# Order of the transposed probabilities and the gate piece within a step of attention

## What was changed

In each step the transposes of unit n-2 stand directly behind the scores of unit n, and the piece stands third. Nothing else differs: the same instructions on every engine, and the same waits in front of each.

```diff
             for n in range(NU + 3):
                 if n < NU:
                     scores(n)
+                if 2 <= n <= NU + 1:
+                    probs_turned(n - 2)
                 if n in PIECE_STEP:
                     piece(PIECE_STEP.index(n))
-                if 2 <= n <= NU + 1:
-                    probs_turned(n - 2)
                 if n >= 3:
                     values(n - 3)
```

## The program it belongs to

```python
def sink_attention(q, k, v, valid, sinks):
    s = jnp.einsum('...qkgd,...skd->...kgqs', q, k) * (SWA_HD ** -0.5)
    s = jnp.where(valid, s, -jnp.inf)
    sink = jnp.broadcast_to(sinks..., s.shape[:-1] + (1,))
    p = jax.nn.softmax(jnp.concatenate([s, sink], axis=-1), axis=-1)[..., :-1]
    return jnp.einsum('...kgqs,...skd->...qkgd', p, v)

def mem_attention(q, mk, mv):
    s = jnp.einsum('bthd,bshd->bhts', q, mk) * (XA_HD ** -0.5)
    return jnp.einsum('bhts,bshd->bthd', jax.nn.softmax(s, axis=-1), mv)

merged = gates[0] * (branches[0] @ w_branch[0])     # gates = sigmoid(x @ w_gate)
```

## The kernel as it stood

| what | value |
|---|---|
| time, median of 3 runs (lowest to highest) | 1163.86 us (1163.76 to 1166.18) |
| the profiled execution: its own time, its span | 1166.63 us, 1164.8 us |
| TensorE matmuls busy | 1137.5 us, 98% |
| TensorE weight loads busy | 1015.6 us, 87% |
| VectorE busy | 616.6 us, 53% |
| ScalarE busy | 450.8 us, 39% |
| GpSimd busy | 145.6 us, 12% |
| mean share of the 16 DMA engines, queue 1 | 28.0% |
| share of TensorE in the chain that ended last | 80% |

### Profiler output for the unedited kernel

How to read it: one execution, slowest core, us unless ns; L and a number is a source line. 1 busy time by engine, 2 the same in 40 slices (tenths; PEclk the granted TensorE clock), 3 DMA queues, 4 the chain that set the end, 5 groups by cost and what they waited for, 6 DMA issues and landing times.

```text
span 1164.8 us, 17950 instructions
## 1 busy us (share of the span) xinstructions
PE 1137.5 (98%) x7217; PEld 1015.6 (87%) x7217; DVE 616.6 (53%) x958; ACT 450.8 (39%) x857; POOL 145.6 (12%) x101
## 2 busy tenths in 40 slices
PE   8999998999998999999999999999999999999997
PEld 8999986676668888899999988998899899889975
DVE  3765447332376455543343236446696278348647
ACT  4453455314464454632122133231365136315620
POOL 3233214121441122210000001000000000000000
PEclk9999999999999999999999999999999999999999
DMA  6223232007262332232212261123122322322132
GB/s 229 73 74 111 80 102 22 19 1 217 69 229 89 109 100 78 87 118 82 81 54 81 87 220 37 37 72 124 58 73 73 109 73 73 108 73 74 55 127 91
DMA packets 53515, 106.78 MB, mean 92 GB/s; under 512 B 10910, under 2 KB 31942, under 8 KB 52294
## 3 DMA queue, kind: packets, MB, share of 16 engines
q1 hardware_dynamic: 53446, 105.81, 28.0%
HBM read 99.32 MB, written 7.40 MB: 92 GB/s over the span
## 4 chain that ended last, share of the span: by engine, by line
PE 80%; DVE 3%; ACT 1%; issue 1%; DMA 0%; DVEq 0%
PE psum L740 26%; PE psum L1184 24%; PE psum L1303 13%; PE psum L878 3%; PE psum L857 3%; PE psum L836 2%; PE psum L1084 1%; PE psum L1101 1%; PE psum L860 1%; PE psum L1063 1%; PE psum L1047 1%; PE psum L884 1%; PE psum L1108 1%; DMA work<-memT 0%; DVE arena L1520 0%
## 5 line engine op out<-in xcount | busy, mean ns | idle before, releaser
L1603 DVE TENSOR_TENSOR w_low<-raw,w_high 128x1024 fp32r<-128x1024 f32 (+2 forms) x56 | 75.9, 1356 | 94.3 <-ACT w_high L2175 93.9
L2175 ACT CAST w_high<-raw 128x1024 fp32r<-128x1024 f32 (+2 forms) x56 | 64.7, 1156 | 128.7 <-PE psum L1184 103.8
L1184 PE MATMUL psum<-w_high,hid_low 128*128 128x512 f32 x280 | 109.0, 389 | 0.0
L1184 PE MATMUL psum<-w_high,hid_high 128*128 128x512 f32 x280 | 109.0, 389 | 0.0
L1184 PE MATMUL psum<-w_low,hid_high 128*128 128x512 f32 x280 | 108.9, 389 | 0.0
L740 PE MATMUL psum<-x_high,w_high 128*128 128x320 f32 x368 | 86.8, 310 | 1.4 <-DVE w_low L1603 1.4
L740 PE MATMUL psum<-x_high,w_low 128*128 128x320 f32 x368 | 86.5, 309 | 0.0
L740 PE MATMUL psum<-x_low,w_high 128*128 128x320 f32 x368 | 86.5, 309 | 0.0
L740 PE MATMUL psum<-xa_high,wa_high 128*128 128x320 f32 x320 | 74.8, 315 | 2.2 <-DVE xa_low L1379 2.2
L740 PE MATMUL psum<-xa_high,wa_low 128*128 128x320 f32 x320 | 73.5, 311 | 0.0
L740 PE MATMUL psum<-xa_low,wa_high 128*128 128x320 f32 x320 | 73.3, 311 | 0.0
(11 more groups left out here) (379 smaller groups left out, 2700.3 us busy)
## 6 DMA issues: line engine op xcount, KB each, us to landing
raw<-w_tiles SPq DMA_DIRECT2D x60, 512.0 KB, 3.5
raw<-w_mix SPq DMA_DIRECT2D x15, 768.0 KB, 4.3
ring<-w_h SPq DMA_DIRECT2D x18, 512.0 KB, 3.6
ring<-w_piece SPq DMA_DIRECT2D x24, 256.0 KB, 2.7
pair_raw<-w_tiles SPq DMA_DIRECT2D x12, 512.0 KB, 4.4
work<-cmkT SPq DMA_DIRECT2D x8, 512.0 KB, 4.1
work<-cmv SPq DMA_DIRECT2D x8, 512.0 KB, 5.4
mem_w<-w_mem SPq DMA_DIRECT2D x11, 256.0 KB, 2.7
```

Of the source, the lines that this page charges most:

```text
L1184: mm = pe.matmul(column_quads(ps[bank][:, :]), act[part][:, k, tok(t)], column_quads(weights[weight])[:, :, kk * P:(kk + 1) * P], start=st ...
L1603: dve.tensor_tensor(w_low[slot][:, 0:width], raw[slot][:, 0:width], w_high[slot][:, 0:width], ALU.subtract).then_inc(sem("low_out"), 1)
L2175: act.copy(w_high[slot][:, 0:width], raw[slot][:, 0:width]).then_inc(sem("high_out"), 1)
```

## Forecast, written ahead of the run

It took TensorE as the limit, busy 142.12 of 143 us where the change acts. Losses of 9.1 + 1.3 + 2.1 = 12.5 us gave a forecast of 1176.4 us, range 1169.5 to 1181.5 us.

## On the chip

New time over old: 1.0105, so slower.

With the transposes ahead of the piece the kernel took 1177.70 us (median of 4 runs, 1177.36 to 1179.01), against 1165.02 us before on the same chips. The ratio is 1.0105 with a 95% interval of 1.009 to 1.012: the change makes the kernel slower, by about 12.2 us (10.5 to 14.0).

The account below looks back on a forecast made before the run.

Parts of the forecast that it names:

- The mechanism: After steps without a piece, transposes wait for bank ps4, whose ScalarE copy stands behind the exponentials of unit n-1.
- middle term: In the steps behind one without a piece, transposes wait about 1.5 us (window) or 0.75 us (memory), 9.1 us together.
- start term: In step 2, transposes wait for the first probabilities; today's 3 us wait behind absorbs most, leaving 1.3 us.
- this step's scores: ScalarE's exponentials of unit n-1, ahead of the bank's copy, were said to start only after these and VectorE's maximum.
- The end: At the end of attention, the bank's copy stands behind a 2.3 us cast the last piece no longer covers: 2.1 us.
- The way to the other side: In steps with pieces, ScalarE and VectorE, served earlier, run ahead and meet every transpose in time: about 1163 us.
- nothing is given back: The matmuls that follow run back to back, so none of the 12.5 us lost is recovered.

## Review

### Why the prediction was right

The forecast was 1176.4 us in a range of 1169.5 to 1181.5; measured were 1177.7 us, and a loss of 12.2 us against a forecast 12.5. The mechanism was the one forecast. That the sum came within 0.3 us is in part luck: its middle term was 0.7 us too large, its start term 0.4 us too small, and the median of the kernel before alone moved by more than that, from 1163.9 to 1166.1 us between series.

The main cause: TensorE was busy for 142.1 of 143 us in attention, and the four transposes of a step were moved to a place where the bank they write is still full. ScalarE empties it behind the exponentials of the step before, which hang on TensorE's own scores of that step. (The prediction wrote "this step's scores"; the code and the trace say those of the step before.) The gate piece, 3.5 us of matmuls, used to cover that round trip. After a step without a piece only its transposes, its values and the next scores lie between, 2.15 us in step 26 to 27 of the kernel before (464.13 to 466.28 us), and TensorE waits. With the new order in those eight steps alone the kernel lost 9.9 us (7.2 to 12.7; 8.7 us by its trace); with it in twenty steps that follow a piece it lost nothing (ratio 1.0005, 0.9993 to 1.0017); and with ScalarE's copy put ahead of the exponentials, the changed kernel got back 5.9 us by its median.

Term by term:

- Eight steps behind one without a piece, forecast 9.1 us. Right in kind and close in size: the eight steps grew by 8.7 us in the changed kernel, and by as much when only these steps were swapped; the middle of attention grew by 8.4. The idle rows say 1.56, 1.56, 1.46 and 1.46 us for step 5 and the three other steps behind a window unit (forecast 1.6 and 1.5) and 0.50 to 0.58 for the four behind a memory unit (forecast 0.75). The idle rows of the latter count short, since idle time starts at the modelled end of the scores: from scores to transposes it is 0.97 us in an undisturbed step (449.93 to 450.90 us before) and 1.66 us in step 24 of the changed kernel (459.74 to 461.40), a loss of 0.69. Compare starts, not only idle time.
- The start, forecast 1.3 us, in the trace 1.7. The first transposes, in step 2, wait 4.8 us for the first probabilities, while the step's piece, which needs none of them, stands behind them. Most of this only replaced a 3.1 us wait and one of 0.8. With the copy wait of step 3, 0.79 us, which the forecast doesn't name, the idle time of the start grew by 1.5 us. The last quarter of a microsecond is left over; a longer run of matmuls at half clock (below) would fit it, but no run isolates it.
- The end, forecast 2.1 us, in the trace 2.1: the transposes wait 0.84 us behind the gate's two activations and the copy (0.40 before), and 1.49 us behind a 2.33 us cast that stands ahead of the copy in ScalarE's queue. The forecast named the cast alone and put all 2.1 us on it; the size was right, the split wasn't. With only the four steps at both ends swapped the kernel lost 3.5 us (2.3 to 4.5), against 1.3 + 2.1 forecast.
- The way to the other side, that ScalarE and VectorE would run ahead and meet the transposes, doesn't happen. They can't run ahead, because their work in a step starts at the scores of that step: in step 26 of the changed kernel VectorE stood idle for 3.15 us until those scores were done. This was the strength of the forecast: the latency of the loop behind a window unit, 3.5 us from the end of the scores to a free bank, could be read off the trace before (464.13 to 467.67 us) and is the same in the changed kernel (472.52 to 476.05). Behind a memory unit, which has no masks, it is 2.5 us (451.06 to 453.52 before).
- That nothing is given back held nearly: the 666 us behind attention are the same within 0.1 us, and only the 0.5 us of the ten shorter steps come back.

The timeline of the end in the kernel after shows the copy behind the cast (start, duration, then as above):

```profile
501.42 0.63 PE L1084 MATMUL psum<-cst,work 128*128 128x128 f32 x4 [0.84 <-ACT work L2198]
501.48 2.33 ACT L2252 CAST o_high<-arena 128x2560 fp32r<-128x2560 f32 x1
...
503.71 0.58 ACT L2198 COPY work<-psum 128x512 f32<-128x512 f32 x1
...
504.44 0.63 PE L1084 MATMUL psum<-cst,work 128*128 128x128 f32 x4 [1.49 <-ACT work L2198]
```

The pattern has a name in the Trainium skill's page "Perfetto Trace Analysis": its section "Optimization Strategy" says that a gap that repeats on the engine that should be saturated can mean too few buffers, and "Matmuls" advises rotating independent groups through different PSUM banks, so that the evacuation of one overlaps the next. The trace agrees with the first: eight gaps of 0.5 to 1.6 us, each ended by the copy that frees the one bank. The second wasn't tried: in attention the program gives all eight banks a use. The run with the earlier copy gives an idea of its worth, though: once the bank comes free in time, the probabilities themselves come last in four of the steps, and there 0.7 to 0.8 us of each wait stays.

### What to carry to other kernels

On an engine that is busy 99% of the time with an in-order queue, independent work isn't only work: it is what covers the round trip of the dependent parts. Before moving it, read for each dependent instruction when its last input and its output buffer come free, relative to the instruction that starts that loop, and see what other work lies between the two in the new order, above all in the irregular steps that have less of it.

When several waits stand in front of one instruction, the profile names only the last. Here taking the bank's wait of about 1.5 us away uncovered one of 0.7 to 0.8 us for VectorE; a remedy is worth the difference to the second, not the whole wait.

### What the runs showed of the hardware

The half-speed stretch of TensorE's clock moved with the idle time and doubled, but over a third of it fell into the idle time. Before, it lay behind TensorE's 3.1 us wait for o_low; after, it lies in and behind the 4.8 us wait. Windows view of the kernel before, then of the kernel after (the third figure from the right is the granted clock, where 1.00 is 2.4 GHz and 0.50 is 1.2 GHz):

```profile
351.00:353.00 2.00, 0.00 (x0) 0.00 (x0) 0.78 (x3) 2.00 (x8) 0.00 (x0) 1.00 0.93 320
...
353.00:355.00 2.00, 1.86 (x7) 1.89 (x8) 1.93 (x4) 0.81 (x2) 1.12 (x1) 0.50 0.75 299
355.00:357.00 2.00, 2.00 (x11) 2.00 (x10) 1.45 (x6) 1.19 (x5) 0.16 (x1) 0.64 0.44 93
```

```profile
346.00:349.00 3.00, 0.00 (x0) 0.00 (x0) 2.52 (x7) 1.88 (x7) 0.41 (x1) 0.61 1.00 329
349.00:351.00 2.00, 1.96 (x8) 1.96 (x9) 1.59 (x4) 0.27 (x1) 1.12 (x1) 0.50 0.61 246
351.00:353.00 2.00, 2.00 (x9) 2.00 (x9) 0.54 (x1) 1.43 (x6) 0.00 (x0) 0.50 0.85 252
353.00:355.00 2.00, 2.00 (x14) 1.97 (x12) 1.08 (x4) 0.00 (x0) 0.00 (x0) 0.88 0.99 404
```

Since the clock has only these two levels here, the means give the borders. Before, it is at half from 353.0 to 356.4 us, and the matmuls behind the wait spend 3.3 us in it. After, it is at half from 346.7 to 353.5 us, 6.8 us, of which TensorE is idle for 2.4 and at work for 4.4. The twelve later waits of 0.2 to 1.6 us left the clock at 1.00 throughout.

Where the fall lies isn't fixed by the order of the steps. With the new order in steps 2, 3, 32 and 33 alone the start has the same order and the same 4.8 us wait, but the clock stays at 1.00 through the wait:

```profile
347.00:349.00 2.00, 0.00 (x0) 0.00 (x0) 1.56 (x6) 0.98 (x2) 0.45 (x1) 1.00 1.04 354
349.00:351.00 2.00, 1.86 (x9) 1.86 (x10) 1.69 (x5) 0.17 (x1) 1.22 (x1) 0.59 0.62 250
351.00:353.00 2.00, 2.00 (x10) 2.00 (x10) 0.44 (x1) 1.53 (x6) 0.00 (x0) 0.56 0.80 248
```

It is at half for 3.4 us (349.4 to 352.8), all of it at work, and the stretch from first scores to first values took 21.56 us, not 22.00: one microsecond less of work at half clock, 0.44 us less time. A forecast from the trace before can't tell which of the two comes.
